# An expert loop on one core: round 0's down product moved ahead of round 1's turning and gate product

**Profile.** How to read it: one execution, slowest core, us unless ns; L and a number is a source line. 1 busy time by engine, 2 the same in 40 slices (tenths; PEclk the granted TensorE clock), 3 DMA queues, 4 the chain that set the end, 5 groups by cost and what they waited for, 6 DMA issues and landing times. The chain is left out here.

```text
span 908.2 us, 18989 instructions
## 1 busy us (share of the span) xinstructions
PE 844.1 (93%) x8238; PEld 481.1 (53%) x8238; DVE 434.3 (48%) x895; ACT 251.6 (28%) x492; POOL 88.9 (10%) x136
## 2 busy tenths in 40 slices
PE   5999999999989995799998799997999999999997
PEld 3555555545556774688888555442344443334333
DVE  4321366222557885768887568654231000002258
ACT  5002222322678772223322302222111111111110
POOL 1180000000000000222221000210000000000040
PEclk9999999999999996799999899998999999999999
DMA  9999999673890000002222494288999999999693
GB/s 342 332 254 408 374 396 352 233 265 113 308 390 32 14 12 29 12 5 61 85 63 58 109 317 189 115 307 339 422 411 427 426 426 428 427 427 426 244 340 117
DMA packets 72548, 227.90 MB, mean 251 GB/s; under 512 B 10644, under 2 KB 15820, under 8 KB 66064
## 3 DMA queue, kind: packets, MB, share of 16 engines
q1 hardware_dynamic: 61120, 201.38, 58.4%
q0 software_dynamic: 5552, 16.95, 5.2%
q10 hardware_dynamic: 5792, 8.35, 2.4%
HBM read 166.98 MB, written 59.67 MB: 250 GB/s over the span
## 5 line engine op out<-in xcount | busy, mean ns | idle before, releaser
L2471 PE MATMUL ps<-arena 128*32 128x512 f32 (+2 forms) x832 | 170.6, 609 | 6.0 <-DMA arena<-in_exp_gate_dram 5.5
L2471 PEld LDWEIGHTS ps<-arena 128*32 128x32 f32 (+2 forms) x832 | 59.4, 135 | 106.7 <-issue 106.1
L1015 PE MATMUL ps<-arena 128*128 128x128 f32 (+1 forms) x384 | 106.8, 435 | 0.0
L1015 PEld LDWEIGHTS ps<-arena 128*128 128x128 f32 x384 | 58.4, 190 | 50.6 <-issue 48.9
L2338 PE MATMUL ps<-arena 128*128 128x512 f32 x160 | 72.1, 596 | 2.0 <-PEq L1519 2.0
L2523 PE MATMUL ps<-arena 128*32 128x512 f32 (+2 forms) x368 | 70.7, 594 | 0.0
L751 DVE SCALAR_TENSOR_TENSOR arena<-arena 128x128 f32<-128x128 f32 (+3 forms) x56 | 30.9, 552 | 69.9 <-ACT arena L658 68.4
L894 PE MATMUL ps<-arena 128*128 128x512 f32 (+1 forms) x160 | 52.4, 486 | 0.0
L2971 DVE TENSOR_TENSOR arena<-arena,ps 128x512 f32<-128x512 f32 x12 | 8.2, 687 | 89.3 <-ACT arena L2231 89.3
L2338 PEld LDWEIGHTS ps<-arena 128*128 128x128 f32 x160 | 29.1, 190 | 33.6 <-issue 33.6
L2523 PEld LDWEIGHTS ps<-arena 128*32 128x32 f32 (+2 forms) x368 | 23.7, 130 | 39.4 <-issue 38.6
(11 more groups left out here) (412 smaller groups left out, 1330.3 us busy)
## 6 DMA issues: line engine op xcount, KB each, us to landing
gathered_tokens<-arena SPq DMA_DIRECT2D x16, 2560.0 KB, 21.1
arena<-in_exp_up_dram SPq DMA_DIRECT2D x16, 2048.0 KB, 18.4
arena<-in_exp_gate_dram SPq DMA_DIRECT2D x16, 2048.0 KB, 16.0
arena<-in_exp_down_dram SPq DMA_DIRECT2D x16, 2048.0 KB, 17.2
arena<-in_w_mod_dram SPq DMA_DIRECT2D x12, 2048.0 KB, 15.0
arena<-in_w_in_dram SPq DMA_DIRECT2D x4, 2048.0 KB, 12.7
expert_outputs<-arena ACTq DMA_DIRECT2D x10, 512.0 KB, 10.6
arena<-in_x_sample_dram SPq DMA_DIRECT2D x8, 512.0 KB, 9.3
```

The source lines that it names most:

```text
L1015: mm = pe.matmul(ps[:, b, 0:hi - lo], ring_of(what)[:, k, (e % 4) * P:(e % 4) * P + P], hT[:, k, lo:hi], start=(k == 0), stop=(k == KT - 1))
L2471: mm = pe.matmul(ps[c:c + m, b, :], xgT[:, k, c:c + m], w[n % 3][:, k, :], start=(k == 0), stop=(k == KT - 1))
```

**Timings so far.**

| what | value |
|---|---|
| profiled execution, its time | 910.12 us |
| its span in the trace | 908.2 us |
| TensorE (PE) busy | 844.1 us, 93% of the span |
| VectorE (DVE) busy | 434.3 us, 48% |
| ScalarE (ACT) busy | 251.6 us, 28% |
| PE waits at L2471, from 600 us on | 5.5 us for a gate load, once; 0.5 us issue |
| gate load that ended that wait | issued 619.55, landed 8.48 us later |
| round 1's rows (load, L1964) | issued 616.31; turned on PE from 620.98, 1.17 us |
| down weights of expert 0 | load issued at 600.50 |
| turning of hidden values (L2489) | 0.65 to 0.75 us a round |
| rounds 1 to 10, one gate product to the next | 22.3 us |
| DMA, 640 to 840 us | 415 to 429 GB/s |
| gate loads (L2118), issue to landing | 11.1 / 17.3 / 24.6 us (min, median, max) |
| last pair of gate loads | issued 817.78, used from 856.34 |
| DMA, 847 to 856 us | 34 GB/s |
| store of round 9's results (chain of waits) | 856.14, 11.39 us; then a gather and VectorE work to the end |

**Computes.**

```python
D_MODEL, D_EXPERT, N_EXPERTS = 1024, 512, 16
def hier_moe(h, lp):
    x = h.reshape(B * T, D)
    ...                                    # router: one of 4 groups, then two of its 4 experts
    out = jnp.zeros_like(x)
    for e in range(N_EXPERTS):
        hid = jax.nn.silu(x @ lp['exp_gate'][e]) * (x @ lp['exp_up'][e])
        out = out + combine[:, e:e + 1].astype(x.dtype) * (hid @ lp['exp_down'][e])
    return out.reshape(B, T, D)
```

**Patch.** On TensorE, `down(0)` now stands directly behind `h_turn(0)`, and `x_turn(1)` behind it; the loop leaves out `down(0)` in round 1 and is otherwise the same. On ScalarE, `h_out(0)` stands ahead of `x_out(1)`.

```diff
@@ ScalarE @@
                 act.activation(e2, e2, ACT.Exp).then_inc(e2_ok, 1)
+                h_out(0)
                 x_out(1)
-                h_out(0)
                 for r in range(1, NR):
                     sigmoid(r)
@@ TensorE @@
                 products(0, wu, UP, 0, KT).then_inc(u6_mm, 1)
-                x_turn(1)
                 h_turn(0)
                 pe.wait_ge(slot_ok, 3)
+                down(0)
+                x_turn(1)
                 for r in range(1, NR):
                     gate_up(r)
                     if r + 1 < NR:
                         x_turn(r + 1)
+                    if 1 < r <= STORED:
+                        down(r - 1)
                     if r <= STORED:
-                        down(r - 1)
                         h_turn(r)
```

**Outcome.** Run time went up by 1.4%.

The changed kernel takes 921.12 us (median of 4 runs, 919.56 to 922.62) against 908.48 us for the kernel before beside it (908.08 to 908.80): ratio 1.0139, 95% interval 1.0121 to 1.0157. It is 12.6 us slower, where 6.3 us faster was predicted.

A forecast was written before the change was run, and what follows sets the result against it. TensorE was taken to bound the loop from round 1 on. Filling the hole ahead of it with round 0's down product starts round 2's gate product 6.3 us earlier: 908.45 - 6.3 = 902.2 us, range 900.8 to 905.3.

The forecast's parts named there:

- So the down product runs from about 622.2 to 629.2: Round 0's down product on TensorE, moved into the hole before round 1's gate product: 7.09 us, after turning and copy.
- The sum without the load: Hole between rounds 0 and 1: filled by the down product, round 2's gate product starts at 647.4 instead of 653.67.
- The lead: From round 2 on: the 6.3 us gained last, as all later rounds, the last store and the tail move as a block.
- the small pauses: TensorE before round 2: no pause over 2 us, full clock, gate product 13.9 us; a clock drop loses up to 3 us.
- The rival that was named: Saturated DMA queues: faster requests pile up, weights come late, last store and gathers are delayed, about 911 us; slower 0.03.

**Why the prediction was wrong.**

**The main cause.** Round 0 holds rows of two experts, so its down product needs two sets of down weights. Expert 0's were there. Expert 1's load was issued only at 618.6 us, as the third of four loads of 2 MB, just when the product is now wanted, and landed at 636.0. TensorE stood idle for 16.8 us. In the old order that load had until 646, behind round 1's gate and up products, and its landing at about 638 was never seen as a wait. With expert 1's rows made to read expert 0's weights, so that this one wait fell away and all else stayed, the kernel took 903.5 us, 6.3 us less than the kernel before beside it (909.7). With the load put first of the four, it landed 8.6 us after its issue instead of 17.4, and the kernel took 911.6 us beside 909.0; the changed kernel itself took 921.1 beside 908.5.

**The step that failed.** "So the down product runs from about 622.2 to 629.2"; in the changed kernel it ran from 636.2 to 644.7. The prediction listed the product's inputs as the hidden values, their turning and their copy, and looked up the issue of one down load, expert 0's at 600.5 us. The down load of expert 1 was left out. It was to be seen before the run: round 0 is shared by both experts, and in the old trace two down loads were issued behind the gate load that itself landed only at 628.0, the first of them, expert 1's, at 620.4. The trace of the old order showed no wait at the down product, which says only that the weights were there at 646 us, not at 622.

**The balance.** From the end of round 0's up product to round 2's gate product the old order took 33.8 us, the new order without the wait 27.8, and the changed kernel 45.3. The 17.5 us between the last two are the idle time of 16.8 us, less the 0.8 us of waiting for a copy that it hides, and 1.4 us because the down product began at a lowered clock (granted 0.50 in the middle of the idle time; 8.53 instead of 7.09 us).

**What held.** The sum without the load was right: -6.3 us was forecast, and -6.0 us in the trace and -6.3 us in the medians were measured once the wait was away. Counted from the end of round 0's up product, the down product was forecast 2.4 us behind it, round 1's gate product 11.6 and round 2's 27.6; in the trace without the wait they came at 2.4, 11.7 and 27.8 us, with 13.94 us for round 1's gate product where 13.9 was forecast. The lead also lasted: with everything 6 us ahead, gate loads took 23.7 us to land in the median instead of 17.3, and no weight load of the loop took more than 32.0 us; the trace has no wait for weights behind them. The granted clock stayed at 1.00 over the small pauses, as forecast.

**The rival that was named** ("weights come late in several rounds", about 911 us) was not what happened. There was one late load, in round 0, and no wait for weights in any later round of the changed kernel. That the time rose, as that rival has it, does not bear it out.

**Why the plain mend gives little.** Issuing expert 1's down load 20 us earlier removes the wait, but the kernel took 906.7 us, 2.4 less than the kernel before beside it (ratio 0.9976, interval up to 1.0004, so no gain is shown) and not 6.3. That load then runs beside the last scatter of token rows, which took 9.6 us to land instead of 3.6; the queue that waits for the scatter issued expert 2's gate load 5.7 us later against the up product. In the old order the early load alone cost 4.3 us. No run tried a place for the load that spares the scatter.

**What to carry to other kernels.**

Before work is moved ahead, list every input of it, one by one, with the time at which each lands, for each expert or tile that shares the product; a wait that the old trace does not show proves only that the input was there at the old place. When one queue carries several large loads, the landing time of the one that is newly needed is set by its place in the queue, and the order of the loads has to follow the order of the work. A load that is moved into a gap in time takes from what runs there: look for a short transfer that others wait for, such as the scatter here.

**What the runs showed of the hardware.**

- Half of a product that is packed by columns took as long as the whole: 16 matmuls with 64 columns took 7.05 us, 32 on both halves of the array 7.09 us.
- Four loads of 2 MB issued within 1.4 us on one queue landed one behind the other, 8.5, 12.9, 17.4 and 23.1 us after their issues; put first instead of third, the same load landed after 8.6 us.
- The last scatter from GpSimd's queue took 3.6 us to land in the kernel before, 3.8 in the changed kernel, 4.1 with expert 1's down load first of the four, and 9.5 to 9.6 us with one more 2 MB load outstanding on SyncE's queue. The Trainium skill says in "DMA: Bandwidth & Descriptors", section Queues, rings and completion order, that each DMA engine goes round-robin between the queues it has work for. With the new order and expert 1's down load issued early, the trace shows such turns only late: of two scatters issued at 608.3 and 609.6 us no packet moved before 612 us, while SyncE's queue moved 110; then 52 beside 49 until 615 us, and the last 236 beside 12. In the changed kernel, with a scatter issued at 609.4, the first packets moved before 611 us.
- Pauses of 0.8 to 1.1 us left the granted clock at 1.00. An idle stretch of 4.8 us ahead of round 1's gate product was followed by a product of 16.5 us instead of 13.9, with 0.67 granted between 632 and 640 us. In 16.8 us of idle time the granted clock fell to 0.50, and the product behind it took 8.5 us instead of 7.1.
